# A layered one-core model kernel: the feed-forward layer's 256-column chunk is computed last instead of first

**Profiler page.** The page is one execution under the profiler, slowest core; times in us unless marked ns, Lnnn a source line. Parts: engine busy times, 40 slices in busy tenths (PEclk is TensorE's granted clock), DMA queues, the critical chain, the costliest instruction groups (busy, mean ns, idle before and its releaser), DMA issues. The chain is left out here.

```text
span 2134.3 us, 25646 instructions
## 1 busy us (share of the span) xinstructions
PE 1927.1 (90%) x9324; PEld 1618.6 (76%) x9324; DVE 1565.5 (73%) x1478; ACT 1179.8 (55%) x1263; POOL 107.9 (5%) x105
## 2 busy tenths in 40 slices
PE   8748978999986799999999999999999989588957
PEld 8648867888774688888888888888888878477746
DVE  6587355898767588898888889988888865546544
ACT  5411214444437376677677676777767654555364
POOL 1000000111010000000000000000000000400040
PEclk9868659999986799999999999999999999679958
DMA  7300004898541299999999999999999944204410
GB/s 262 106 1 1 30 20 168 306 341 309 179 146 40 99 346 363 352 373 337 372 349 364 346 360 379 329 373 355 365 342 363 379 134 143 70 10 150 143 40 20
DMA packets 161947, 489.01 MB, mean 229 GB/s; under 512 B 8177, under 2 KB 13425, under 8 KB 161744
## 3 DMA queue, kind: packets, MB, share of 16 engines
q1 hardware_dynamic: 153536, 458.21, 58.9%
q0 software_dynamic: 8336, 29.81, 3.9%
HBM read 485.36 MB, written 2.62 MB: 229 GB/s over the span
## 5 line engine op out<-in xcount | busy, mean ns | idle before, releaser
L2399 DVE TENSOR_TENSOR expert_weights_low<-BIG,expert_weights_high 128x2048 fp32r<-128x2048 f32 x336 | 750.2, 2286 | 55.6 <-ACT expert_weights_high L2951 55.5
L2951 ACT ACTIVATE expert_weights_high<-BIG 128x2048 fp32r<-128x2048 f32 x336 | 625.4, 1922 | 63.0 <-DMA BIG<-in_o_moe_up 36.6
L1146 PE MATMUL bank<-expert_weights_high,expert_x_high 128*128 128x512 f32 x896 | 351.5, 392 | 3.0 <-DVE expert_x_low L2464 2.8
L1148 PE MATMUL bank<-expert_weights_low,expert_x_high 128*128 128x512 f32 x896 | 349.0, 390 | 0.0
L1147 PE MATMUL bank<-expert_weights_high,expert_x_low 128*128 128x512 f32 x896 | 348.8, 389 | 0.0
L1802 DVE TENSOR_TENSOR weights_at<-BIG,weights_at 128x2048 fp32r<-128x2048 f32 (+2 forms) x100 | 219.8, 2198 | 122.0 <-ACT weights_at L2645 120.6
L2645 ACT ACTIVATE weights_at<-BIG 128x2048 fp32r<-128x2048 f32 (+2 forms) x100 | 183.6, 1836 | 197.0 <-DMA BIG<-in_e_ffn_down 38.4
L1146 PE MATMUL bank<-weights_at,x_high 128*128 128x512 f32 (+2 forms) x608 | 243.1, 400 | 18.6 <-DVE x_low L1829 8.7
L1147 PE MATMUL bank<-weights_at,x_low 128*128 128x512 f32 (+2 forms) x608 | 239.7, 394 | 0.0
L1148 PE MATMUL bank<-weights_at,x_high 128*128 128x512 f32 (+2 forms) x608 | 239.0, 393 | 0.0
L1146 PEld LDWEIGHTS bank<-expert_weights_high,expert_x_high 128*128 128x128 f32 x896 | 168.3, 188 | 37.3 <-DVE expert_x_low L2464 3.0
(11 more groups left out here) (400 smaller groups left out, 2493.0 us busy)
## 6 DMA issues: line engine op xcount, KB each, us to landing
BIG<-in_o_moe_gate SPq DMA_DIRECT2D x112, 1024.0 KB, 5.1
BIG<-in_o_moe_up SPq DMA_DIRECT2D x112, 1024.0 KB, 5.3
BIG<-in_o_moe_down SPq DMA_DIRECT2D x112, 1024.0 KB, 5.0
BIG<-in_w_ada POOLq DMA_DIRECT2D x48, 512.0 KB, 4.9
BIG<-in_w_in SPq DMA_DIRECT2D x20, 1024.0 KB, 5.0
BIG<-in_o_w_qkv SPq DMA_DIRECT2D x12, 1024.0 KB, 5.0
BIG<-in_e_w_in SPq DMA_DIRECT2D x10, 1024.0 KB, 5.4
BIG<-in_e_ffn_gate SPq DMA_DIRECT2D x10, 1024.0 KB, 5.1
```

The source lines that it names most:

```text
L1146: mm(b, high_l, high_r, start=start, stop=False, skip_group_check=not check)
L1148: last = mm(b, high_l, low_r, start=False, stop=stop, skip_group_check=not check)
L2399: tt_(E_WL[q % E_SLOTS], half(q % E_SLOTS), E_WH[q % E_SLOTS].bitcast(F32), SUB).then_inc(w_low, 1)
L2951: f(E_WH[q % E_SLOTS], half(q % E_SLOTS), ACT.Copy).then_inc(w_high, 1)
```

**Starting point.**

| what | value |
|---|---|
| median of 3 runs | 2136.98 us (2135.1 to 2137.33) |
| the profiled execution: its own time | 2136.06 us |
| its span | 2134.3 us |
| TensorE matmul busy | 1927.1 us (90%) |
| VectorE busy | 1565.5 us (73%) |
| ScalarE busy | 1179.8 us (55%) |
| HBM traffic over the span | 229 GB/s |

**Computes.**

```python
D_MODEL, SEQ, FFN_DIM = 1024, 256, 2816

def swiglu(x, wg, wu, wd):
    return (jax.nn.silu(x @ wg) * (x @ wu)) @ wd

# even layer of first_block
x = x + even_mixer(h, ...)
h = rms_norm(x, e_ln_ffn[j])
x = x + swiglu(h, e_ffn_gate[j], e_ffn_up[j], e_ffn_down[j])
# odd layer: x = x + diff_attention(...), then x = x + moe_swiglu(...)
```

**Patch.** The list of chunks starts with the five chunks of 512 columns, and the chunk of 256 columns comes last. All loops, buffers, loads and semaphores follow the list; which columns a chunk holds moves with it, so that the sum over chunks has the same terms in another order. The number of chunks and of weight halves stays, and so does the number of VectorE's `ada` steps for each position in the loop.

```diff
-FFN_CHUNKS = [(0, FFN % BANK)] + [(FFN % BANK + c * BANK, BANK) for c in range(FFN // BANK)]
+FFN_CHUNKS = [(c * BANK, BANK) for c in range(FFN // BANK)] + [(FFN // BANK * BANK, FFN % BANK)]
```

**Outcome.** New time over old: 1.0024, so close to no change.

With the chunk of 256 last the kernel takes 2139.87 us (median of 20 runs, 2136.82 to 2144.21) against 2135.3 us before (20 runs, 2130.01 to 2139.38) in the same comparison: ratio 1.0024, 95% interval 1.0017 to 1.0032. It is slower, by about 5 us. The profiled execution took 2140.47 us, with a span of 2138.7 us.

The account below looks back on a forecast made before the run. TensorE was taken to bound the layer's middle, with VectorE and the DMA rings close behind. The front's -6.4 us and the end's +5 summed to about -1.5 us: 2135.5 us, no measurable change, range 2129 to 2142 us.

Parts of the forecast that it names:

- the front: First edge of the layer: a long first chunk lets weights arrive in time, so TensorE's waits there go, about -6.4 us.
- the end: Last edge of the layer: TensorE's work shrinks, VectorE becomes the limit, and TensorE waits longer, together about +5 us.
- the final addition: End of the layer, behind two accumulations of VectorE: TensorE should wait 4 us more than before.
- The two terms of the end: TensorE's waits of some 2 us for hidden values and 4 us more at the final addition, together put at about +5.
- the three early waits of TensorE: Low part of x 1.89 us, first 512-wide gate half 2.20, next up half 2.31: all expected to go.
- The wait for the hidden values: Step of the last, short chunk: TensorE should wait some 2 us for VectorE's hidden values.
- a count of VectorE's busy time: Last chunk's step: VectorE still has some 27 us of lows, accumulations and evictions; TensorE's work falls to 23 us.
- a less likely case: Last step: five 1 MB loads on DMA rings 92% busy delay VectorE; end loses 12 us, 2143 us; slower's chance 0.18.

**Why the prediction was wrong: the front paid as forecast, the end cost two to three times as much.**

**The main cause.** In every step of the loop VectorE also does accumulations for a later layer, each 2.35 us of VectorE and a load of 1 MB. The last step keeps five of them, while the short chunk takes some 11 us of TensorE's work out of it. TensorE then waits 5.33 us for the hidden values of the short chunk (the gate's activation times the up projection, which VectorE forms) and 5.32 us at the final addition to X, where the kernel before waited 0 and 1.24 us, and works at half clock behind the first of these waits. The front gives 6.9 us of waits back, the end takes more: ratio 1.0024 (1.0017 to 1.0032). With only VectorE's order changed at the end, so that the hidden values and the final addition come ahead of the accumulations, the same chunk order takes 0.9974 (0.9964 to 0.9985) of the time before; the same two moves in the kernel with the short chunk first give 0.9999 (0.9989 to 1.0009). So the order of chunks is worth about 5 us, and VectorE's order at the end took that and as much again.

**The sum.** The forecast was 6.4 us saved at the front and some 5 us lost at the end, so no measurable change. The two terms of the end, 2 us for the hidden values and 4 us at the final addition, make 6 and not 5; with 6 the forecast is still no measurable change.

**The front was right.** The prediction had the three early waits of TensorE (1.89, 2.20 and 2.31 us) go, for 6.4 us. They went, and one of 0.48 us in mid-layer, which it had not named, with them: 6.9 us.

**The final addition was right.** TensorE was to wait there 4 us longer than before, behind two accumulations of VectorE; it waited 5.32 us in place of 1.24, 4.1 us more. With VectorE's part of the last five accumulations cut to 64 columns, the wait was 1.18 us.

**The wait for the hidden values was mis-sized: the step that failed.** The prediction put it at some 2 us, beside a count of VectorE's busy time. It measured 5.33 us, with another 0.88 us for the low part of the last full chunk's hidden values ahead of it. VectorE takes its instructions in program order, and one of those ahead of the hidden values, the low part of half a down-projection matrix (what ScalarE's rounding leaves of it), found its weights not there: VectorE idled 3.58 us while ScalarE waited 5.52 us for the DMA. The Trainium skill states the order too ("PSUM — Partial Sum Buffer", Engine vs sequencer instructions): "ScalarE/VectorE/GpSimdE queues are strict FIFO." The trace agrees: the last matmul of the short up projection began at 517.43 us, and the hidden values were begun at 528.98 us, straight behind the accumulation that ended then.

That idle time of VectorE was there before the change too, 3.92 us at the same place, and VectorE's whole stretch up to the hidden values took 12.4 us before and 12.1 us after. Before, it was done when TensorE came; the half-length up projection then took some 5 us out of TensorE's work beside it, and that came back as waits. The size of the wait could so be read from the trace of the kernel before. With the loads for the accumulations cut down the idle time went and the wait was 1.82 us; with VectorE's work in them cut down instead it was 2.76 us; with the hidden values formed ahead of them it was gone. That 1.82 us is near the forecast 2 is no confirmation, since the prediction gave no working for its 2 us. It had the full DMA rings only as a less likely case, in which the end loses 12 us and the kernel takes 2143 us.

**The clock was left out.** The prediction had no term for it. After the wait of 5.33 us TensorE ran at a granted clock of 0.50, which is 1.2 of 2.4 GHz, for the whole of 530 to 540 us, and the 32 one-column matmuls of this stage took 6.83 us. With the hidden values formed first, and no wait, they took 3.63 us, and the kernel was about 8 us faster than the changed one (0.9987 against 1.0024) although its waits were only 2.6 us shorter in the trace. The Trainium skill says of the clock ("TensorE: Matmul & The Clock Gate", Part 1: The HAM clock gate) that "the default state is throttled, and activity releases the throttle"; the fall behind the idle stretch agrees with it. How much of the 5 us is the clock stays open: the kernel before also fell to 0.50 in 530 to 535 us with no wait ahead of it, only the one-column matmuls.

**What did not hold on the way.** It was expected that the accumulations of the last step could simply be done earlier, in the first two steps, where VectorE had room. The end became as short as expected, but TensorE waited 4.26 us in the third step for the low part of weights that stood behind three accumulations, the last of which waited 3.23 us for its own load. The kernel took 2138.75 us, by its ratio (1.0025, 1.0012 to 1.0037) no faster than with the accumulations left at the end.

**What to carry to other kernels.**

A step that gets shorter for the bound engine keeps the side work that the loop gives to each step; divide that work, and the bytes that it loads, by the step's new length before moving a short step to the end. For each engine that works in program order list what stands ahead of the one instruction that the bound engine waits for, and ask of each whether its own input is in time; busy time alone missed 3.58 us here. Idle time of a side engine that costs nothing today (3.92 us in the kernel before) can be paid in full once the bound engine's work beside it shrinks, so read the side engine's whole stretch, idle time included, from the trace before. Before deciding between two orders, put the instructions that others wait for ahead of the side work: with that done the chunk order made the kernel 5.6 us faster than before, and without it 5 us slower.

**What the runs showed of the hardware.**

A long idle stretch of TensorE cost more than itself. The same 32 one-column matmuls took 6.83 us behind 5.33 us of idle time, with the granted clock at 0.50 in 530 to 535 us, 5.38 us behind 2.76 us (VectorE's work in the last accumulations cut down) and 4.40 us behind 1.82 us (their loads cut down). Without a wait ahead of them they took 3.63 to 4.80 us in five traces: 3.63 with the hidden values first and in the control with both moves in the kernel before, 4.55 in the kernel before, 4.79 with both moves and the short chunk last, and 4.80 with the last step's accumulations done in the first two steps. So the wait of 1.82 us left nothing behind it that stands out, and those of 2.76 and 5.33 us did.

The fall also came without an idle stretch, and not in every trace: around the same matmuls the kernel before fell to 0.50 (530 to 535 us), while the control with both moves in the kernel before stayed at 1.00 through 520 to 545 us:

```profile
530.00:535.00 5.00, 5.00 (x24) 4.14 (x23) 3.40 (x4) 1.92 (x1) 0.00 (x0) 1.00 0.94 374
535.00:540.00 5.00, 5.00 (x24) 4.14 (x23) 4.86 (x5) 1.92 (x1) 1.05 (x2) 1.00 0.76 240
```

The clock also differs between executions of one kernel: over 35 executions of the kernel before, the mean granted clock lay between 0.909 and 0.917 and the time between 2130.73 and 2141.63 us, longer mostly where the clock was lower (correlation -0.73). So one trace can't tell a difference of 2 or 3 us that lies in the clock; the ratios over many runs can.
